# Token order, zero padding, ScalarE scaling of x1 and three more split rows in an eight-core streaming layer

## The edit

The tokens are put in the order [8 sample | halos | chunks], so that the gap falls away and every unit has 140 tokens (138 behind the halo). The convolution works on two parts of 76 elements, which overlap in their source row, instead of one row of 142; two small tiles are padded with zeros for it. Some copies and adds that were in two or three pieces become one. The scaling of x1 by the norm's gain moves from DVE to ACT. Units `a` 3, `val` 3 and `val` 4 are split instead of whole. The high halves of three slots (the slots of `a` 3, `val` 3 and `a` 4) are made on ACT behind the last scaling of x1, and their low halves on DVE around the norm's factor steps. At the start there are 5 idle products instead of 3, then a wait for the first weights and 2 more.

```diff
-A_AT = HALO
+HA_AT = HALO + SHARE
+A_AT = HA_AT + HALO
 B_AT = A_AT + CHUNK
-HS_AT = B_AT + CHUNK
-S_AT = HS_AT + HALO
-NA = S_AT + SHARE
+NA = B_AT + CHUNK
+NG = NA - HALO
...
-NF = NA + HALO
-NG = NF - HALO
-WITH_GAP = ((0, 0, F_HB), (F_HB, B_AT - HALO, NA))
+CONV_STEP = B_AT - HALO
+CONV_IN = 2 * B_AT
+CONV_OUT = 2 * CONV_STEP
+NT = CONV_STEP + B_AT
...
-            "a": m < 4 or m > 20, "val": m % 4 == 0 or m < 4 or m > 20}.get(kind, False)
+            "a": m < 3 or m > 20, "val": m in (8, 12, 16, 20) or m < 3 or m > 20}.get(kind, False)
...
-IDLE = (7, 3, 2)
+IDLE = (7, 5, 2)
...
+HIGHS_IN_NORM = (UNIT["val", 0], UNIT["a", 1], UNIT["val", 1])
+LOWS_IN_NORM = (UNIT["a", 1], UNIT["val", 1], UNIT["a", 2])
...
-                act.activation(cv[:, f % ROWS_DEEP], a_row[:, f % 2, 0:NG], ACT.Identity, bias=column("conv_b", f), scale=column("conv_w", f))\
+                act.activation(conv_parts(f), row_parts(f)[:, :, 0:CONV_STEP], ACT.Identity, bias=column("conv_b", f), scale=column("conv_w", f))\
...
+            def scaled(m):
+                act.wait_ge(x1_ready, m + 1)
+                act.activation(xn[:, m, :], x1[:, m, :], ACT.Copy, scale=column("ffn_g", m)).then_inc(source["x1g"], 1)
+
+            def highs_ahead(n):
+                for c in slots_ahead(n, AHEAD_HI):
+                    weight_high(c)
...
-                for c in slots_ahead(n, AHEAD_HI):
-                    weight_high(c)
+                if n not in HIGHS_IN_NORM:
+                    highs_ahead(n)
...
                 if kind == "o" and m:
                     squares(m - 1, x1[:, m - 1, :], x1_ready, sq2_ready, acc2_step)
+                    scaled(m - 1)
...
                 if (kind, m) == ("a", 0):
                     squares(KT - 1, x1[:, KT - 1, :], x1_ready, sq2_ready, acc2_step)
+                    scaled(KT - 1)
+                    for i in HIGHS_IN_NORM:
+                        highs_ahead(i)
...
-                for to, a, b in WITH_GAP:
-                    last = dve.tensor_tensor(x1[:, m, to:to + b - a], first[:, a:b], other[:, a:b], ALU.add)
-                last.then_inc(x1_ready, 1)
+                dve.tensor_tensor(x1[:, m, :], first[:, 0:NA], other, ALU.add).then_inc(x1_ready, 1)
...
-                a, c = a_row[:, f % 2], cv[:, f % ROWS_DEEP]
+                a, c = row_parts(f), conv_parts(f)
...
-                dve.scalar_tensor_tensor(c, a[:, i:NG + i], column("conv_w", i * FT + f), c, ALU.mult, ALU.add).then_inc(conv_step, 1)
+                dve.scalar_tensor_tensor(c, a[:, :, i:CONV_STEP + i], column("conv_w", i * FT + f), c, ALU.mult, ALU.add).then_inc(conv_step, 1)
...
-                if n not in LOWS_BEHIND:
+                if n not in LOWS_BEHIND + LOWS_IN_NORM:
                     lows_ahead(n)
...
-                    dve.tensor_scalar(xn[:, m, :], x1[:, m, :], column("ffn_g", m), None, ALU.mult).then_inc(source["x1g"], 1)
                 if (kind, m) == ("a", 0):
-                    add_squares(KT - 1, sq2_ready, acc2_step, NF)
+                    add_squares(KT - 1, sq2_ready, acc2_step, NA)
+                    lows_ahead(LOWS_IN_NORM[0])
+                    lows_ahead(LOWS_IN_NORM[1])
                     mean_squares(1, mcol2)
-                    factor_rows(1, rstd2[:], rstd2_ready, 1)
-                    dve.tensor_tensor(a_op[:], xn[:], rstd2[:].unsqueeze(1).broadcast_to([P, KT, NF]), ALU.mult).then_inc(source["x1n"], KT)
+                    lows_ahead(LOWS_IN_NORM[2])
+                    factor_rows(1, ((rstd2[:, 0:NA], 0),), rstd2_ready)
+                    dve.tensor_tensor(a_op[:], xn[:], rstd2[:, 0:NA].unsqueeze(1).broadcast_to([P, KT, NA]), ALU.mult).then_inc(source["x1n"], KT)
...
                 idle_products(IDLE[1], UNUSED_BANK)
+                pe.wait_ge(w_in[0], 16)
+                idle_products(IDLE[2], UNUSED_BANK)
                 pe.wait_ge(row_by_act, 2)
```

More of the change, by code:

```diff
@@ L263, in program @@
         bias = put(late, "bias", [P, DEEP, 2 * P])
-        a_op = put(late, "a_op", [P, KT, NF])
+        a_op = put(late, "a_op", [P, KT, NA])
         q = put(late, "q", [P, KT, P])
-        o = x1 = put(late, "o_x1", [P, KT, NF])
-        hl1 = put(late, "hl1", [P, KT * 2 * NA], F32R)
+        o = x1 = put(late, "o_x1", [P, KT, NA])
+        hl1 = put(late, "hl1", [P, KT, 2 * NA], F32R)
         s = pa = put(late, "s_pa", [P, KT, NA])
@@ L272, in program @@
         sc = put(late, "sc", [P, SC_DEEP, 2 * HALF])
-        a_row = put(rest, "a_row", [P, 2, F_HB - HALO + 2 * (NF - F_HB)])
+        a_row = put(rest, "a_row", [P, 2, CONV_IN])
         vv = put(rest, "vv", [P, ROWS_DEEP, NG])
-        cv = put(rest, "cv", [P, ROWS_DEEP, NG])
+        cv = put(rest, "cv", [P, ROWS_DEEP, CONV_OUT])
         gsrc = put(rest, "gsrc", [P, ROWS_DEEP, NG])
@@ L301, in program @@
         xa = sb("xa", [P, KT, NA])
-        xn = sb("xn", [P, KT, NF])
-        hl0 = sb("hl0", [P, KT * 2 * NF], F32R)
-        b0 = sb("b0", [P, KT, NF], BF16)
+        xn = sb("xn", [P, KT, NA])
+        hl0 = sb("hl0", [P, KT, 2 * NA], F32R)
+        b0 = sb("b0", [P, KT, NA], BF16)
         u = merged = x2 = sb("u_merged_x2", [P, KT, NA])
-        sq = sb("sq", [P, SQ, NF])
+        sq = sb("sq", [P, SQ, NA])
         acc = sb("acc", [P, TOK])
@@ L324, in program @@
         st = sb("st", [P, SC_DEEP, 3, 2])
-        tmp = sb("tmp", [P, 3, NF])
+        tmp = sb("tmp", [P, 3, NT])
         mb = sb("mb", [P, 2, NA])
-        rstd2 = sb("rstd2", [P, NF])
+        rstd2 = sb("rstd2", [P, NT])
+        rstd_a = sb("rstd_a", [P, NA])
         av = sb("av", [P, 2, NG])
@@ L334, in program, with two_parts, row_parts, conv_parts @@
         bs = row[:, ROW_BS:].rearrange("p (g t) -> p g t", g=GROUPS)
-        def views(width, src, hl, b):
-            return src[:, :, 0:width], hl[:, 0:KT * 2 * width].rearrange("p (k t) -> p k t", k=KT), b[:, :, 0:width]
+        OPERANDS = {"xn": (xn, hl0, b0), "a": (a_op, hl1, b1), "o": (o, hl0, b0), "merged": (merged, hl1, b1),
+                    "x1g": (xn, None, None), "x1n": (a_op, hl0, b0)}
         def halves_of(hl):
-            return hl.rearrange("p k (h t) -> p k h t", h=2)
-        OPERANDS = {"xn": views(NA, xn, hl0, b0), "a": views(NA, a_op, hl1, b1), "o": views(NA, o, hl0, b0),
-                    "merged": views(NA, merged, hl1, b1), "x1g": (xn[:], None, None), "x1n": views(NF, a_op, hl0, b0)}
+            return hl[:].rearrange("p k (h t) -> p k h t", h=2)
+        def two_parts(row):
+            return bass.AP(tensor=row.tensor, offset=row.offset, ap=[list(row.ap[0]), [CONV_STEP, 2], [1, B_AT]])
+        def row_parts(f):
+            return a_row[:, f % 2].rearrange("p (c t) -> p c t", c=2)
+        def conv_parts(f):
+            return cv[:, f % ROWS_DEEP].rearrange("p (c t) -> p c t", c=2)
         LATER = {"u": u, "gb": gate_b, "ga": gate_a, "pa": pa}
@@ L560, in _ @@
                 pool.wait_ge(x_in[X_PIECE[k]], 16)
-                pool.tensor_copy(xa[:, k, :], x[:, k, XA_AT:XA_AT + NA]).then_inc(xa_kept, 1)
-            pool.wait_ge(zeroed, 5)
+                pool.tensor_copy(xa[:, k, HA_AT:NA], x[:, k, XA_AT:SC])
+                pool.tensor_copy(xa[:, k, 0:HA_AT], x[:, k, SC:SC + HA_AT]).then_inc(xa_kept, 1)
+            pool.wait_ge(zeroed, 7)
             factor(0, rcol, mcol)
@@ L713, in begin_convolution @@
                     act.wait_ge(g_ready, f - ROWS_DEEP + 1)
-                act.activation(cv[:, f % ROWS_DEEP], a_row[:, f % 2, 0:NG], ACT.Identity, bias=column("conv_b", f), scale=column("conv_w", f))\
+                act.activation(conv_parts(f), row_parts(f)[:, :, 0:CONV_STEP], ACT.Identity, bias=column("conv_b", f), scale=column("conv_w", f))\
                     .then_inc(conv_begun, 1)
             def gelu_gates(f):
-                pair = cv[:, f % ROWS_DEEP:f % ROWS_DEEP + 2, :]
+                pair = cv[:, f % ROWS_DEEP:f % ROWS_DEEP + 2, 0:NG]
                 act.wait_ge(conv_step, 2 * f + 4)
@@ L814, in _ @@
             dve.memset(means[:], 1.0 / D).then_inc(means_ready, 1)
-            for part in (w2[0:64, :, 64:P], w2[64:P, :, 0:64], qx[:, :, XTOK:XQ]):
+            for part in (w2[0:64, :, 64:P], w2[64:P, :, 0:64], qx[:, :, XTOK:XQ], tmp[:, :, NA:NT], rstd2[:, NA:NT]):
                 dve.memset(part, 0.0).then_inc(zeroed, 1)
@@ L830, in mean_squares, with factor_rows @@
                 dve.tensor_scalar(dst[:], ps[:, value_bank, 0:dst.shape[-1]], EPS, None, ALU.add).then_inc(mcol_ready, 1)
-            def factor_rows(n, dst, ready, count):
+            def factor_rows(n, dst, ready):
                 dve.wait_ge(spread, n + 1)
-                dve.tensor_copy(dst, ps[:, value_bank, 0:dst.shape[-1]]).then_inc(ready, 1)
-                dve.wait_ge(ready, count)
+                for to, at in dst:
+                    last = dve.tensor_copy(to, ps[:, value_bank, at:at + to.shape[-1]])
+                last.then_inc(ready, 1)
+                dve.wait_ge(ready, 1)
             def low_halves(name, k0, k1):
```

(64 more changed lines are left out.)

46 lines of the change are left out of this document (21 added, 25 removed).

## The program it belongs to

```python
h = rms_norm(x, ln_mix_g)
u, vg, q, k, v, gates = split(h @ w_in)
a_out = gelu(u) * (w_s @ layer_norm(gelu(vg)) + b_s)          # chunks of 128, chunk-causal
b_out = sliding_window_attention(q, k, v)                     # 16 heads, 4 kv heads, sinks, ALiBi
x = x + (sigmoid(g_a) * (a_out @ w_pa) + sigmoid(g_b) * (b_out @ w_pb)) @ w_o
a, val = split(rms_norm(x, ln_ffn_g) @ w_up)                  # 2 x 2816
c = b_conv + sum(w_conv[i] * a_ext[:, i:i + S] for i in range(3))
x = x + (gelu(c) * val) @ w_down
y = rms_norm(x, ln_final_g)
```

## The kernel as it stood

| | value |
|---|---|
| time, median of 3 (lowest to highest) | 291.06 us (291.01 to 291.36) |
| profiled execution: its own time; span | 291.41 us; 289.6 us (core 1) |
| spans of cores 0 to 7 | 288.0, 289.6, 289.3, 289.5, 288.1, 288.3, 289.0, 288.0 us |
| busy: PE, PEld, DVE, ACT, POOL | 278.5 (96%), 257.7, 242.8 (84%), 200.7 (69%), 50.3 us |
| core 1, 158 to 172 us: PE, DVE, ACT busy | 12.92, 12.94, 4.19 of 14.00 us |
| core 1, 172 to 184 us: PE, DVE, ACT busy | 11.35, 7.58, 4.34 of 12.00 us |
| core 1, 200.4 to 227.6 us: PE, DVE, ACT busy; DMA | 27.20, 27.20, 23.97 of 27.20 us; 1.00 |
| weight low halves (L849, DVE, 128x1024) | x98, 116.6 us with the smaller forms |
| down products on PE (L1336, L1348) | 25.6 + 13.0 us, x176 each |
| DVE idle before the factors' two steps (L830, L834) | 1.55 us (for PE L1355), 2.24 us (for PE L1363) |
| core 1, idle of PE before the first real product (L1232, at 8.45 us) | 1.59 us |

### Profiler output for the unedited kernel

How to read it: one execution, slowest core, us unless ns; L and a number is a source line. 1 busy time by engine, 2 the same in 40 slices (tenths; PEclk the granted TensorE clock), 3 DMA queues, 4 the chain that set the end, 5 groups by cost and what they waited for, 6 DMA issues and landing times.

```text
span 289.6 us, 6664 instructions; the slowest of 8 cores (288.0 to 289.6 us)
## 1 busy us (share of the span) xinstructions
PE 278.5 (96%) x2432; PEld 257.7 (89%) x2432; DVE 242.8 (84%) x529; ACT 200.7 (69%) x380; POOL 50.3 (17%) x84
## 2 busy tenths in 40 slices
PE   7899999999999999999999989999999999999992
PEld 3899888998989888888999979999999999999991
DVE  5696397899798879875798984979999998999984
ACT  4896437677358888775949220989989878697910
POOL 0120250024076322000300001101000001114240
PEclk9599999999999999999999999999999999999998
DMA  6999999999956599329689996899999999899402
GB/s 118 328 312 338 289 317 307 306 307 283 328 209 220 218 269 313 148 96 266 231 234 317 273 298 240 223 262 297 320 335 328 317 321 326 213 319 310 162 0 79
DMA packets 23315, 75.15 MB, mean 259 GB/s; under 512 B 3597, under 2 KB 4269, under 8 KB 23284
## 3 DMA queue, kind: packets, MB, share of 16 engines
q1 hardware_dynamic: 22852, 73.75, 80.9%
q0 software_dynamic: 288, 0.70, 0.6%
q10 hardware_dynamic: 144, 0.29, 0.3%
HBM read 73.46 MB, written 1.27 MB: 258 GB/s over the span
## 4 chain that ended last, share of the span: by engine, by line
PE 55%; DVE 27%; ACT 7%; issue 6%; DMA 2%; DVEq 0%; SPq 0%; ACTq 0%
DVE w_lo L849 13%; PE ps L1279 10%; PE ps L1336 8%; PE ps L1263 8%; PE ps L1308 6%; PE ps L1289 5%; PE ps L1348 4%; PE ps L1232 3%; PE ps L1237 3%; ACT w_hi L606 3%; DVE cv L1056 2%; DMA w<-wkv 2%; PE ps L1402 2%; PE ps L1443 2%; PE ps L1425 1%
## 5 line engine op out<-in xcount | busy, mean ns | idle before, releaser
L606 ACT ACTIVATE w_hi<-w 128x1024 fp32r<-128x1024 f32 (+2 forms) x114 | 113.2, 1004 | 11.3 <-PE ps L1263 3.5
L849 DVE TENSOR_TENSOR w_lo<-w,w_hi 128x1024 bf16<-128x1024 f32 (+1 forms) x98 | 116.6, 1208 | 2.2 <-ACT w_hi L606 1.0
L1279 PE MATMUL ps<-hl,w_hi 128*128 128x280 f32 (+1 forms) x592 | 92.5, 301 | 1.4 <-DVEq L901 0.8
L1279 PEld LDWEIGHTS ps<-hl,w_hi 128*128 128x128 f32 x592 | 79.5, 188 | 5.4 <-issue 5.1
L1289 PE MATMUL ps<-b,w_lo 128*128 128x140 bf16 (+1 forms) x592 | 47.8, 225 | 0.0
L1289 PEld LDWEIGHTS ps<-b,w_lo 128*128 128x128 bf16 x592 | 36.4, 98 | 4.1
L616 ACT ACTIVATE tmp<-ps 128x140 f32<-128x140 f32 (+1 forms) x68 | 19.0, 281 | 20.3 <-PE ps L1289 19.6
L1336 PE MATMUL ps<-ghl,w_hi 128*128 128x280 f32 x176 | 25.6, 297 | 0.0
L1308 PE MATMUL ps<-a_op,w 128*128 128x142 f32 (+1 forms) x192 | 24.8, 286 | 0.1
L1308 PEld LDWEIGHTS ps<-a_op,w 128*128 128x128 f32 x192 | 23.7, 189 | 0.4 <-issue 0.4
L1336 PEld LDWEIGHTS ps<-ghl,w_hi 128*128 128x128 f32 x176 | 23.2, 189 | 0.0
(11 more groups left out here) (169 smaller groups left out, 407.0 us busy)
## 6 DMA issues: line engine op xcount, KB each, us to landing
w<-wall SPq DMA_DIRECT2D x124, 512.0 KB, 9.8
w<-wall SPq DMA_DIRECT2D x8, 384.0 KB, 9.3
w<-wkv SPq DMA_DIRECT2D x8, 256.0 KB, 8.1
x<-xt SPq DMA_DIRECT2D x3, 384.0 KB, 8.9
w<-ws SPq DMA_DIRECT2D x1, 512.0 KB, 16.9
x<-xfirst SPq DMA_DIRECT2D x2, 192.0 KB, 4.2
tab<-tabs SPq DMA_DIRECT2D x1, 384.0 KB, 12.3
y<-s_pa SPq DMA_DIRECT2D x1, 280.0 KB, 2.1
```

What stands on the lines that cost most here:

```text
L606: act.activation(high_part(n), raw(n), ACT.Copy).then_inc(w_hi_done, 1)
L849: dve.tensor_tensor(low_part(n), raw(n), high_part(n).bitcast(F32), ALU.subtract).then_inc(w_lo_done, 1)
L1279: pe.matmul(both_halves(n), high_part(slot)[:, P * k:P * k + P], hl[:, k], start=k == 0, stop=k == KT - 1, skip_group_check=True)
```

## On the chip

The edit cost 0.6% of the run time.

| | before | changed |
|---|---|---|
| time | 291.23 us (5 runs) | 292.87 and 292.99 us |
| ratio to before, 95% interval | | 1.006 (1.0038 to 1.0081) |
| profiled execution: time; span | 291.41; 289.6 us (core 1) | 292.87; 291.1 us (core 3) |
| spans of cores 0 to 7 | 288.0, 289.6, 289.3, 289.5, 288.1, 288.3, 289.0, 288.0 | 287.5, 287.5, 290.9, 291.1, 287.6, 290.7, 289.9, 290.1 |
| busy PE, DVE, ACT | 278.5, 242.8, 200.7 us | 278.8, 244.2, 205.7 us |

A forecast was written before the change was run, and what follows sets the result against it. PE was busy for 96% of the span, sharing the limit with DVE in the up-projection and waiting for DVE in the second norm. 291.06 - 1.0 - 0.8 - 0.55 + 0.8 = 289.5, said as 289.2 us, range 287.6 to 290.7.

The forecast's parts named there:

- The three low halves fill DVE idle time of 1.55 and 2.24 us, nearly free: Second norm: three low halves of weights, 1.2 us each, were to fit into DVE's idle time at almost no cost.
- Taking the scaling and the second add off DVE lets it keep up with the output projection, 1.0 us: Output projection and norm: taking the 0.29 us scaling and second residual add off DVE, eight times, was credited 1.0 us.
- Splitting three units gives 0.8 us net: Split units: 0.43 us less PE each, 1.3 us for three; after DVE's extra work, 0.8 us was credited.
- The down products lose 6 of 420 columns, 0.55 us: Down products: two tokens fewer take 6 of 420 columns from each pair, saving 0.55 us of 38.6 us, PE-bound.
- The convolution in two parts costs 0.5 us on DVE, and the shorter columns of the up-projection are hidden behind DVE: Up-projection: 8 more convolution elements cost about 0.5 us on DVE over 22 rows; the column saving there is hidden.
- The longer start costs a core like core 3 0.8 us: Start: four more idle products cost 1.7 us on core 3, about half coming back, +0.8 us; core 1 gains.
- this very way to a slower kernel: Whole kernel: idle products cost 1.7 us, low halves delay factors, split gain is lost: 291.9 us; chance of slower 0.10.

## Review

### Why the prediction was wrong

The kernel was forecast at 289.2 us, 0.6% faster, and took 292.9 us, 1.7 us (0.6%) more than before. The main cause is that the low halves of three weight units were put ahead of the second norm's factors: they made that norm 1.6 us longer (from the first product of the whole pair `a` 0 and `val` 0 to the first product of normalised x1: 10.2 us before, 11.8 changed, and 10.1 us again with the same low halves made behind the normalised x1). Two smaller costs came on top. The four more products of zeros made the slowest core start late: with the old start alone put back, the ratio to before fell from 1.006 to 1.0018, 1.2 us. And the split units cost 0.6 us in the up-projection instead of gaining. Together these three lost about 3.4 us; the rest of the change gained 1.7. The step of the prediction that failed is the one on the low halves.

- **"The three low halves fill DVE idle time of 1.55 and 2.24 us, nearly free": wrong.** This is the failed step. The idle time was there, but the halves did not fit it. They wait for their high halves on ACT, so the first began at 174.30 us, when half of the pause was over; two of them ran until 176.66 us, while PE's sums lay ready since about 175.1. The idle of DVE in the pause was the wait of the critical chain itself, and DVE takes its instructions in order: what stands ahead of the next link delays it by all that sticks out, here 1.4 us. The third half cost time in another way: GpSimd's power of two columns took 1.64 us beside it and 0.72 us with DVE idle. In the Trainium skill, "SBUF — State Buffer", section "SBUF: two separate sides", DVE operations with two SBUF inputs and GpSimd operations that read SBUF take one shared port pair in turn, each for its whole instruction; the trace agrees, as the subtraction started 0.15 us before the power and the power ended 0.6 us behind it. With that half moved behind the normalised x1 the power took 0.72 us again, but the half now stood in front of the multiplication that empties a bank of PSUM for PE, and the norm took 12.0 us.
- **"Taking the scaling and the second add off DVE lets it keep up with the output projection, 1.0 us": right, and a little smaller.** The stretch from `vg` to the pair fell by 0.9 us in every kernel with this part. It fell in the last two units of the output projection, where PE on core 3 had been idle for 0.20 and 0.64 us and now was for 0.17 us in all. PE still waited 0.74 us in the pair, now for ACT's scaling.
- **"Splitting three units gives 0.8 us net": wrong sign.** The up-projection took 68.2 us, against 67.9 before and 67.6 with the token order and ACT's scaling alone. The saving on PE is real but was sized too high: counted from the first product of normalised x1, the unit behind the three split ones began at 10.04 us where it had begun at 11.11, which is 0.36 us a unit and not 0.43. PE lost all of that again and more (it was idle for 1.82 us of the stretch against 0.79), because DVE set the pace: from 200 to 226 us DVE was busy all of the time. The sum had the third unit's low half at nothing, although the text said that a full DVE must pay for it. In fact DVE made 32 low halves there with and without the splits, as that of `a` 4 went into the norm in its place. What no term had is that a split `val` unit is emptied from PSUM by DVE, and a whole one by ACT: two more of these (0.30 us each) are nearly all of the 0.6 us by which DVE was busier (65.6 against 65.0 us), and the stretch became 0.6 us longer. The sizes agree, but no run took these two away alone. That work given to DVE there lengthens the stretch was shown by splitting one unit more without any other change: 1.15 us longer, for a low half of 1.21 us and one such emptying of 0.29. Taking one split back while the three halves stayed in the norm gave only 0.2 us, as DVE then had idle time at the stretch's begin.
- **"The down products lose 6 of 420 columns, 0.55 us": right in kind, smaller.** PE's busy time there fell from 38.6 to 38.2 us, and the stretch from the first down product to the end from 41.6 to 42.0 us to 41.3 to 41.6, by core.
- **"The convolution in two parts costs 0.5 us on DVE, and the shorter columns of the up-projection are hidden behind DVE": the first right in size, the second in part wrong.** The convolution's 44 operations on DVE took 365 ns each instead of 355, 0.4 us in sum. Yet with the order and the scaling alone the up-projection was 0.2 us shorter than before. PE had been idle there for only 0.15 us of 67.9 us, so it had set the pace together with DVE; its shorter products took 0.9 us off its busy time, and 0.6 us of that came back as idle time.
- **"The longer start costs a core like core 3 0.8 us": right.** Its first `vg` product came 0.9 us later (30.0 against 29.1 us), as seven products of zeros ran at 0.45 us each where three had: real work at half pace was exchanged for zeros at half pace, and full pace came at 12.9 us where it had come at 12.8. Cores whose PE had reached full pace before the zeros no longer paused for 0.8 to 1.6 us behind them and had their first `vg` product at 26.5 to 26.8 us, against 27.9 to 29.5 us, which is worth nothing as long as one core in eight is of the other kind. In the Trainium skill, "TensorE: Matmul & The Clock Gate", section "What's actually happening", the clock is low by default and released by activity, at a moment that differs from run to run; the two kinds of cores agree with that.

The prediction had named this very way to a slower kernel, the start's cost together with delayed factors and a split gain lost in a full DVE, and had given it 291.9 us and all slower outcomes a chance of 0.10. That is what happened, and it cost 1.0 us more than priced. The start cost less than the full 1.7 us that this way had for it; but the price left only 0.7 us for the delayed factors (291.9 - 291.06 + 1.0 + 0.55 - 1.7), which cost 1.6, and nothing for the splits beyond their lost gain, which cost 0.6.

The token order with its zeros and ACT's scaling, timed together, were a gain by themselves: 289.47 us, ratio 0.9942 (0.9928 to 0.9957). That this is near the 289.2 us forecast for the whole change is no merit of the forecast, as the kernel timed here leaves out the splits, the halves in the norm and the new start.

### What to carry to other kernels

Idle time of an engine inside a dependent chain is only free for work that is ready at the pause's begin and done before the next link: lay its inputs' ready time, its length and the link's time side by side, and look at what other engines do beside it. Where two engines are full in a stage, move no work to one of them for what it saves on the other, and count all that moves, also who takes the results out of PSUM. Filler at the start is judged on the worst core, not on the one whose gap it fills, and a change of four parts should be timed part by part: here one part was worth 1.7 us, and the other three lost 3.4.

### What the runs showed of the hardware

- GpSimd's power of a 128x2 tile took 0.72 us with DVE idle and 1.64 us, on all eight cores, with a DVE subtraction with both inputs in SBUF (1.21 us) beside it, which on core 3 had started 0.15 us before it.
- The granted clock was recorded as 1.00 in the first 8 us of core 3, while products of 512 columns took 0.43 to 0.45 us each; they took 0.24 us on core 0. At the start the clock is to be read from the durations.
- In the kernel before, PE on core 1 ran three products of zeros in 0.82 us, idled for 1.59 us and went on at half pace.
- After a pause of PE of 2.23 us the granted clock was 0.59 over the next 4 us on one core and 1.00 on another, in one execution of one kernel.
